# Summing gathered expert rows by token in rotating column groups, with the dots' rows in PSUM

**Profiler page.** How to read it: one execution, slowest core, us unless ns; L and a number is a source line. 1 busy time by engine, 2 the same in 40 slices (tenths; PEclk the granted TensorE clock), 3 DMA queues, 4 the chain that set the end, 5 groups by cost and what they waited for, 6 DMA issues and landing times.

```text
span 1870.9 us, 14659 instructions
## 1 busy us (share of the span) xinstructions
PE 1479.4 (79%) x4385; PEld 628.6 (34%) x4385; DVE 1055.4 (56%) x2681; ACT 373.1 (20%) x891; POOL 1212.5 (65%) x1291
## 2 busy tenths in 40 slices
PE   8974887879599677768986677799777777777789
PEld 4553563423144222223432222244222222222233
DVE  4945414866948954445698444448954445444430
ACT  2233231022122111111221111112221111111111
POOL 0007500587776777777677777777777777777763
PEclk9987689899799999999998999999899999999999
DMA  8026071789998999999989999999999999999996
GB/s 325 30 70 165 27 304 50 261 309 338 355 345 328 345 365 409 382 372 411 407 325 337 369 408 408 408 410 347 352 360 410 409 410 410 409 410 409 409 394 229
DMA packets 171054, 618.34 MB, mean 331 GB/s; under 512 B 19728, under 2 KB 25184, under 8 KB 169984
## 3 DMA queue, kind: packets, MB, share of 16 engines
q0 software_dynamic: 156928, 571.18, 79.7%
q1 hardware_dynamic: 14048, 46.22, 7.3%
HBM read 610.52 MB, written 5.19 MB: 329 GB/s over the span
## 4 chain that ended last, share of the span: by engine, by line
POOL 25%; PE 19%; DVE 16%; DMA 14%; issue 9%; ACT 1%; DVEq 0%
PE sb_peer_acc L1546 15%; POOL sb_peer_U L1186 14%; DMA sb_kept_V<-peer_v,sb_kept_expert 13%; POOL sb_kept_V L1195 12%; DVE sb_peer_U L1352 4%; PE sb_peer_pq L1471 3%; DVE sb_peer_hot L1287 1%; DVE sb_peer_f L1290 1%; DVE sb_peer_idx L1239 1%; DVE sb_peer_idx L1231 1%; DVE sb_peer_left L1232 1%; DMA sb_peer_U<-peer_u,sb_kept_expert 1%; DVE sb_peer_val L1236 1%; DVE sb_peer_hot L1289 1%; DMA sb_peer_U<-peer_u,sb_peer_es 1%
## 5 line engine op out<-in xcount | busy, mean ns | idle before, releaser
L1546 PE MATMUL sb_peer_acc<-sb_kept_V,sb_peer_dg 128*128 128x512 f32 (+1 forms) x2176 | 1049.5, 617 | 308.1 <-DMA sb_kept_V<-peer_v,sb_kept_expert 212.6
L1352 DVE CUSTOM_DVE_ANT_0 sb_peer_U<-sb_peer_U,sb_rows_xn 128x1024 f32<-128x1024 f32 x512 | 619.8, 1224 | 545.6 <-DMA sb_peer_U<-peer_u,sb_kept_expert 538.7
L1546 PEld LDWEIGHTS sb_peer_acc<-sb_kept_V,sb_peer_dg 128*128 128x128 f32 (+1 forms) x2176 | 379.1, 188 | 954.4 <-issue 500.1
L1186 POOL DMA_INDIRECT sb_peer_U<-peer_u,sb_kept_expert x512 | 531.1, 1037 | 184.4 <-issue 151.1
L1195 POOL DMA_INDIRECT sb_kept_V<-peer_v,sb_kept_expert x512 | 538.8, 1052 | 170.1 <-issue 105.4
L1428 ACT ACTIVATE sb_peer_dg<-sb_kept_ident,sb_peer_wt 128x128 f32<-128x128 f32 (+1 forms) x544 | 210.8, 395 | 1064.7 <-PE sb_peer_acc L1546 832.6
L1186 POOL DMA_INDIRECT sb_peer_U<-peer_u,sb_peer_es x32 | 39.8, 1243 | 127.0 <-DVE sb_peer_es L1291 105.5
L1471 PE MATMUL sb_peer_pq<-sb_rows_wq,sb_peer_xnT 128*128 128x512 f32 x256 | 115.5, 605 | 1.1 <-ACT sb_peer_xnT L1380 1.1
L626 POOL MEMSET sb_rows_wq<- 16x4096 f32 x1 | 3.5, 3506 | 117.1 <-POOLq L161 117.1
L463 PE MATMUL sb_proj_pz<-sb_proj_w_in,sb_proj_xT 128*128 128x512 f32 (+1 forms) x192 | 72.4, 539 | 7.9 <-DVE sb_proj_xT L292 7.9
L1471 PEld LDWEIGHTS sb_peer_pq<-sb_rows_wq,sb_peer_xnT 128*128 128x128 f32 x256 | 49.5, 194 | 64.7 <-issue 63.1
(11 more groups left out here) (259 smaller groups left out, 989.7 us busy)
## 6 DMA issues: line engine op xcount, KB each, us to landing
sb_peer_U<-peer_u,sb_kept_expert POOLq DMA_INDIRECT x512, 6.6
sb_kept_V<-peer_v,sb_kept_expert POOLq DMA_INDIRECT x512, 6.6
sb_proj_w_in<-w_in SPq DMA_DIRECT2D x8, 640.0 KB, 10.8
sb_kept_V<-w_out SPq DMA_DIRECT2D x1, 4096.0 KB, 15.4
sb_proj_xT<-xT SPq DMA_DIRECT2D x8, 272.0 KB, 9.7
sb_proj_x<-x_tok SPq DMA_DIRECT2D x4, 512.0 KB, 12.4
sb_proj_w_mem<-w_mem SPq DMA_DIRECT2D x1, 2048.0 KB, 19.7
sb_blend_MT<-sb_rows_wq SPq DMA_DIRECT2D x8, 256.0 KB, 10.0
```

Of the source, the lines that this page charges most:

```text
L1186: pool.indirect_dma_start(U[:, n % RU, :], None, d["peer_u"], bass.IndirectOffsetOnAxis(ap=rows(n), axis=0)).then_inc(s_u[n % RU], 16)
L1352: dve.tensor_tensor_reduce(U[:, n % RU, :], U[:, n % RU, :], x, 1.0, 0.0, ALU.mult, ALU.add, a[:, g % 2, n % GRP:n % GRP + 1]).then_inc(s_ ...
L1546: mm = pe.matmul(acc[:r, c, :], dg[:, n % RD, 0:r], V[:, n % RV, c * 512:(c + 1) * 512], start=(s == 0), stop=(s == count[k] - 1))
```

**Old kernel.**

| what | value |
|---|---|
| median of three runs | 1873.16 us (1870.47 to 1877.69) |
| profiled execution | 1872.7 us, span 1870.9 us |
| PE, DVE, POOL busy | 79%, 56%, 65% of the span |
| sums, L1546 | 2176 instructions, 617 ns each on average |
| dots, L1352 | 1224 ns, and 82 ns to read the accumulator |
| sum read from PSUM and added, L1322, 128 x 1024 | 1218 ns |
| gathers of U and V, L1186 and L1195 | 512 each for the prompt, 32 each for the sample rows |
| first U gather; first V gather of prompt rows (step 66) | 323.9 us; 490.9 us |

**Reference program.**

```python
s1 = einsum('chd,kd->chk', q[:, :, 0], k1);  s2 = einsum('chd,kd->chk', q[:, :, 1], k2)
v1, i1 = top_k(s1, 16);  v2, i2 = top_k(s2, 16)
sc, ci = top_k((v1[..., :, None] + v2[..., None, :]).reshape(c, 8, 256), 16)
expert = take(i1, ci // 16) * 128 + take(i2, ci % 16)
gate = softmax(sc)
a = einsum('chkd,cd->chk', u_tab[expert], xc)
wgt = gate * gelu(a)
y = einsum('chk,chkd->cd', wgt, v_tab[expert])
```

**Patch.** V gathers of the prompt tiles go by token: one gather takes the 128 expert rows of one token, so that TensorE sums over the partitions, with a stationary of 32 columns in which one column holds the token's weights and the rest is zero. Tokens of four column groups take turns. For that, the expert numbers and the weights of a tile are transposed on TensorE once they are all known, and V runs 130 steps behind U (34 for the sample rows, as before). ScalarE writes four tokens' weight columns at once in place of four diagonals. The normalised rows of the tile in work are copied into PSUM, and the dots read them there. The next tiles' query parts stand 24 steps apart.

```diff
-        LAG = 34
-        WEIGH = LAG - 1
-        ROWS_OUT, QTURN, QUERY_OUT, SCORE, EXPS, ROUTE, GATES = 3, 4, 7, 8, 22, 50, 62
-        query = {(1, b): 8 * (b - 1) for b in range(1, 4)}
-        query.update({(k, b): first[k - 1] + 6 + 8 * b for k in range(2, NT) for b in range(4)})
+        LAG, LAGV = 34, SLOTS + 2
+        WEIGH = GRP + 2
+        ROWS_OUT, QTURN, QUERY_OUT, SCORE, ROUTE, EXPS, GATES = 3, 4, 6, 7, 14, 16, 24
+        EXPERTS_TURN, EXPERTS_OUT = 18, 20
+        query = {(1, b): 34 + 8 * (b - 1) for b in range(1, 4)}
+        query.update({(2, b): 62 + 24 * b for b in range(4)})
+        query.update({(k, b): first[k - 1] + 10 + 24 * b for k in range(3, NT) for b in range(4)})
...
+                    if 0 <= n - LAG < first[1]:
+                        m = n - LAG
...
+                    if n - LAGV >= first[1]:
+                        m = n - LAGV
+                        k, s = steps[m]
+                        if s == 0:
+                            pool.wait_ge(s_ee, k)
+                        pool.wait_ge(s_mm, m - RV + 1)
+                        t = s % 4 * NSMP + s // 4
+                        pool.indirect_dma_start(V[:, m % RV, :], None, d["peer_v"],
+                                                bass.IndirectOffsetOnAxis(ap=eT[:, k - 1, t:t + 1], axis=0)).then_inc(s_v[m % RV], 16)
...
-                    dve.tensor_tensor_reduce(U[:, n % RU, :], U[:, n % RU, :], x, 1.0, 0.0, ALU.mult, ALU.add,
+                        dve.tensor_tensor_reduce(U[:, n % RU, :], U[:, n % RU, :], xps[:, :], 1.0, 0.0, ALU.mult, ALU.add,
                                                  a[:, g % 2, n % GRP:n % GRP + 1]).then_inc(s_dot, 1)
...
+                def rows_to_psum(k):
+                    if k:
+                        act.wait_ge(s_dot, first[k])
+                        act.wait_ge(s_xn, k + 1)
+                    else:
+                        act.wait_ge(s_xs, 64)
+                    act.activation(xps[:, :], K.xn[:, order[k], :] if k else xs[:, :], ACT.Copy).then_inc(s_xp, 1)
...
-                    dst, src = (dg[:, n % RD, :], K.ident[:, :]) if k else (dg[:, n % RD, 0:NSMP], ident4[:, :])
-                    act.activation(dst, src, ACT.Copy, scale=wt[:, g % 2, n % GRP:n % GRP + 1]).then_inc(s_dg, 1)
+                    m = n - LAGV
+                    if first[1] <= m < NS and m % 4 == 0:
+                        k, s = steps[m]
+                        v = (m - first[1]) // 4
+                        if v >= RW:
+                            act.wait_ge(s_mm, first[1] + 4 * (v - RW + 1))
+                        act.activation(spot[:, v % RW, :, NSMP - 1], wT[:, k % 2, :].rearrange("p (j r) -> p j r", r=NSMP)[:, :, s // 4],
+                                       ACT.Copy).then_inc(s_spot, 1)
...
+                def turn_weights(k):
+                    pe.wait_ge(s_wt, first[k + 1] // GRP)
+                    if k + 1 < NT:
+                        pe.wait_ge(s_sr, part(k + 1, 2) + 1)
+                    pe.transpose(psc[:, 0, 0:P], wt[:, k % 2, :], K.ident[:, :]).then_inc(s_wx, 1)
...
+                def add_token(m):
+                    k, s = steps[m]
+                    v, r, j = (m - first[1]) // 4, s // 4, s % 4
+                    if s == 0:
+                        pe.wait_ge(s_y, k)
+                    if j == 0:
+                        pe.wait_ge(s_spot, v + 1)
+                    pe.wait_ge(s_v[m % RV], 16 * (m // RV + 1))
+                    for c in range(2):
+                        mm = pe.matmul(acc[j * NSMP:(j + 1) * NSMP, c, :], spot[:, v % RW, j, NSMP - 1 - r:2 * NSMP - 1 - r],
+                                       V[:, m % RV, c * 512:(c + 1) * 512], start=(r == 0), stop=(r == NSMP - 1))
+                    mm.then_inc(s_mm, 1)
```

More of the change, by code:

```diff
@@ L1056, in experts @@
     with Stage(nc, "peer") as S:
-        RU, RV, RD = 7, 8, 4
+        RU, RV, RD, RW = 7, 8, 4, 2
         GRP = TOPK
@@ L1066, in experts @@
         V, wo, g2, keys, iotaf, ident4 = K.V, K.wo, K.g2, K.keys, K.iota, K.ident4
-        dg = S.sb("dg", [P, RD, P])
+        dg = S.sb("dg", [P, RD, NSMP])
         a = S.sb("a", [P, 2, GRP])
         ga = S.sb("ga", [P, 2, GRP])
-        wt = S.sb("wt", [P, 2, GRP])
+        wt = S.sb("wt", [P, 2, SLOTS])
+        wT = S.sb("wT", [P, 2, P])
+        ef = S.sb("ef", [P, 2, SLOTS])
+        eT = S.sb("eT", [P, NT - 1, P], U32)
+        spot = S.sb("spot", [P, RW, 4, 2 * NSMP - 1])
         xs = S.sb("xs", [P, D])
@@ L1105, in experts @@
         pq = S.ps("pq", [P, 2, 512])
-        psc = S.ps("psc", [P, 4, 512])
+        psc = S.ps("psc", [P, 2, 512])
+        xps = S.ps("xps", [P, D])
         s_om = S.sem("out_summed")
@@ L1113, in experts @@
         s_xs = S.sem("sample_rows_spread")
+        s_xp = S.sem("rows_in_psum")
         s_xt = S.sem("rows_turned")
@@ L1135, in experts @@
         s_ch = S.sem("dve_chain")
-        LAG = 34
-        WEIGH = LAG - 1
-        TURN_OUT = 2
-        ROWS_OUT, QTURN, QUERY_OUT, SCORE, EXPS, ROUTE, GATES = 3, 4, 7, 8, 22, 50, 62
-        query = {(1, b): 8 * (b - 1) for b in range(1, 4)}
-        query.update({(k, b): first[k - 1] + 6 + 8 * b for k in range(2, NT) for b in range(4)})
+        s_et = S.sem("experts_turned")
+        s_ee = S.sem("experts_by_token")
+        s_wx = S.sem("weights_turned")
+        s_we = S.sem("weights_by_token")
+        s_zero = S.sem("spots_zeroed")
+        s_spot = S.sem("spots")
+        LAG, LAGV = 34, SLOTS + 2
+        WEIGH = GRP + 2
+        TURN, TURN_OUT = -4, -2
+        ROWS_OUT, QTURN, QUERY_OUT, SCORE, ROUTE, EXPS, GATES = 3, 4, 6, 7, 14, 16, 24
[3 more added lines that the diff above has]
+        query.update({(k, b): first[k - 1] + 10 + 24 * b for k in range(3, NT) for b in range(4)})
         ROUTE0, GATES0 = 16, 24
-        RESIDUAL, LAST_NORM = (26, 30, 34), 3
-        RESULT = LAG + 2
+        RESIDUAL = (26, 30, 34)
+        NSTEP = NS + LAGV
         def due(n, behind):
             return [kb for kb, at in query.items() if at + behind == n]
-        out_banks = [acc[:, :, :], acc[:, :, :], acc[:, :, :], psc[:, 2:4, :], psc[:, 0:2, :]]
+        out_banks = [acc[:, :, :], acc[:, :, :], acc[:, :, :], psc[:, :, :], acc[:, :, :]]
         with S.block() as block:
@@ L1173, in _ @@
             def _(pool):
[L1175 to L1179, removed]
+                for n in range(NSTEP):
                     if n < NS:
@@ L1185, in _ @@
                             pool.wait_ge(s_dot, n - RU + 1)
+                        row = K.expert[:, order[k], s:s + 1] if k else es[:, s:s + 1]
                         pool.indirect_dma_start(U[:, n % RU, :], None, d["peer_u"],
-                                                bass.IndirectOffsetOnAxis(ap=rows(n), axis=0)).then_inc(s_u[n % RU], 16)
-                    m = n - LAG
-                    if m >= 0:
+                                                bass.IndirectOffsetOnAxis(ap=row, axis=0)).then_inc(s_u[n % RU], 16)
+                    if 0 <= n - LAG < first[1]:
+                        m = n - LAG
                         if m == 0:
@@ L1195, in _ @@
                         pool.indirect_dma_start(V[:, m % RV, :], None, d["peer_v"],
-                                                bass.IndirectOffsetOnAxis(ap=rows(m), axis=0)).then_inc(s_v[m % RV], 16)
+                                                bass.IndirectOffsetOnAxis(ap=es[:, m:m + 1], axis=0)).then_inc(s_v[m % RV], 16)
+                    if n - LAGV >= first[1]:
[7 more added lines that the diff above has]
+                                                bass.IndirectOffsetOnAxis(ap=eT[:, k - 1, t:t + 1], axis=0)).then_inc(s_v[m % RV], 16)
             @block.vector
@@ L1225, in best @@
                     dve.wait_ge(s_sc, n + 1)
-                    sc = [psc[:r, b, m * P:(m + 1) * P] for m in range(4)]
+                    sc = [psc[:r, b % 2, m * P:(m + 1) * P] for m in range(4)]
                     for m in range(4):
@@ L1290, in numbers, with experts_by_token @@
                         step(dve.tensor_reduce(F[e], hot[:r, 0:n, :], AX.X, ALU.add))
+                    if k:
+                        if k >= 3 and b == 0:
+                            dve.wait_ge(s_et, k - 2)
+                        dve.scalar_tensor_tensor(ef[:, k % 2, b * n:(b + 1) * n], F[0], float(PK), F[1], ALU.mult, ALU.add)
                     dve.scalar_tensor_tensor(K.expert[:r, order[k], b * n:(b + 1) * n] if k else es[:, :], F[0], float(PK), F[1], ALU.mult, ALU.add).then_inc(s_id, 1)
+                def experts_by_token(k):
+                    dve.wait_ge(s_et, k)
+                    dve.tensor_copy(eT[:, k - 1, :], psc[:, 1, 0:P]).then_inc(s_ee, 1)
                 def gates(k, b):
@@ L1313, in weights @@
                     dve.wait_ge(s_ga, g + 1)
-                    if g >= 2:
-                        dve.wait_ge(s_dg, GRP * (g - 1))
-                    tt(wt[:, g % 2, :], ga[:, g % 2, :], gate, ALU.mult).then_inc(s_wt, 1)
```

(115 more changed lines are left out.)

**After the run.** Run time went down by 0.66%.

The kernel with the change takes 1861.55 us (median of four runs, 1859.01 to 1864.2), 0.9934 of the time before, with a 95% interval of 0.991 to 0.9958: 12 us faster, just under half of what was forecast. The profiled execution took 1859.01 us, its span is 1857.2 us.

What follows compares the result with a forecast made beforehand. Gathers at 1.28 us bound the kernel: step 66 at 491 us, 182 us without V, 1144 us of gathers, about 20 for routings, 8 for sum and store, 2 for span make 1847 us; predicted 1848, range 1822 to 1882.

Steps and rivals of the forecast that it cites:

- the term put at nothing: In the dots: reading one operand from PSUM was taken as neutral, with no time gained or lost.
- PSUM as a source is neutral: In the dots: reading the normalised rows from PSUM changes nothing; a dot stays at 1.31 us.
- TensorE's sharing and routings in a run make the loss in the bursts, spacing removes it: In bursts of four routings (366 and 335 GB/s): routings 24 steps apart, a routing and 24 dots fitting into 61 us.
- The rotation makes TensorE fast enough for an end of V alone: At the end: TensorE well under 1.28 us a step instead of 1.72, so V gathers run at the DMA's pace.
- The stretch without V takes 182 us: Steps 66 to 162: VectorE is the limit, 96 dots of 1.31 us plus four routings of 14 us, 182 us.
- Eight later routings cost 1 to 4 us each, about 20 us: After 673 us: eight routings still drain the seven U buffers, 1 to 4 us each, about 20 us.
- the forecast sum of 1847 us: Whole kernel: 1817 us through the gathers, about 20 for routings, about 8 for last sum and store, 2 for span.
- the last sum and store: After the last gather, at the kernel's end: the final sum and store add about 8 us.

**Why the forecast had the direction, half of the size and the wrong reason.**

**The cause.** The kernel is faster because the dots read one operand in PSUM. With two operands in SBUF a gather issue on GpSimd that meets dots takes up to 2 us instead of 0.95 us, and behind a routing, where dots run back to back, the gathers then fall behind the DMA. It is not only there: the steps from 162 to 190, with no routing among them, took 78 us before and 72 us with the PSUM source alone. The PSUM source put alone into the kernel before gave 1844.6 us (0.9867 of before, 26 us less). The whole change gave 1861.6 us (0.9934), so the summing by token and the order that comes with it cost 13 to 17 us beside the PSUM source (by the ratios, by the times); without it, with the dots' rows in SBUF, that order took 1932.3 us, 3.1% more than before. So the forecast direction came out right by luck: it rested on the order of the work, which alone makes the kernel slower, and the gain came from the term put at nothing. The Trainium skill, "SBUF — State Buffer", section "Who interferes with whom", says that a VectorE instruction with two SBUF inputs contends with a GpSimd instruction that reads SBUF, and one with at most one SBUF input, outside the two-port modes, does not. The traces agree, the row numbers of a gather lying in SBUF: up to 2 us beside dots of two SBUF operands, at most 0.962 us for the prompt tiles' U gathers beside dots with one in PSUM.

**"PSUM as a source is neutral": wrong, the step that failed first.** It was judged by the dot's own time, which indeed stays (1224 and 1219 ns). The cost lay with the neighbour: the mean issue fell from 1037 and 1052 ns to 948 and 949 ns.

**"TensorE's sharing and routings in a run make the loss in the bursts, spacing removes it": wrong on the spacing.** The bursts are the stretches before in which four routings follow each other and the gathers fall to 335 and 366 GB/s. With the routings back at eight steps apart the changed kernel took 1862.8 us, 1 us more. With the PSUM source alone and the routings still in a run, 26 us were gained. The 50 steps around one such run (from the dot of step 220 to that of step 270) took 143 us before and 136 us with the PSUM source alone, against 128 us at full pace (2.56 us a step): the PSUM source takes back about half of that burst's loss. How much TensorE's share of the bursts cost by itself was not measured apart.

**"The rotation makes TensorE fast enough for an end of V alone": right.** With tokens of four column groups in turn, that end runs at 407 GB/s; with 32 steps in a row in one group it ran at 322 GB/s, 1.72 us a step, and the kernel took 1915.2 us, 54 us more. But the old end cost less than this suggests: it had 35 steps of TensorE alone (60.3 us); the new order has 130 V gathers alone and so needs the rotation not to lose. The Trainium skill, "TensorE: Matmul & The Clock Gate", section "Why this matters for your kernels", says that matmuls with a small M (the columns of the stationary, 32 here) run at the same time when the output of each lands in a column group of its own. The trace agrees with 125 gathers against 99 in the same 170 us.

**"The stretch without V takes 182 us": right in size (188 us), by another path.** In the stretch, steps 66 to 162, only U is gathered. The forecast had dots 1.31 us apart; behind a routing they run 1.14 us apart, and further on 1.28 us apart, as the gathers come. GpSimd issues them 1.25 us apart (96 x 1.25 = 120 us), and its five waits through routings add 66 us. Three routings moved out of the stretch gave back 28 to 32 us (1829.8 us).

**"Eight later routings cost 1 to 4 us each, about 20 us": mis-sized, the term that takes most from the forecast gain.** GpSimd waits 4.0 to 8.3 us in each, 44 us in all, because seven U buffers don't last through a routing, and the gathers from 669 us on took 38 us more than at full pace. With eight U buffers in place of seven the kernel took 1832.6 us, 29 us less, about 22 us of it in this part.

**The sum.** Against the forecast sum of 1847 us the routings and the other losses after 669 us were 18 us dearer, the stretch without V 6 us, and the last sum and store 2 us cheaper. The shorter issues brought step 66 10 us earlier, at 481 us; with the dots' rows put back in SBUF it stood at 490 us, about where it was before (491 us). That makes 1847 + 18 + 6 - 2 - 10 = 1859 us, the profiled execution's time.

**What to carry to other kernels.**

Where GpSimd issues gathers beside VectorE, look at the longest issue and what VectorE runs at that moment, not at VectorE's own time: an operand moved from SBUF to PSUM left a dot as long as it was and took 26 us off the kernel. When a reordering splits two interleaved streams into a stretch of one, a mixed stretch and a stretch of the other, price each end by its own limit, and keep long pieces of VectorE work out of the stretch in which only VectorE's stream runs. A buffer ring has to last as long as the longest piece of work that stops its reader: here one more buffer was worth 29 us, and seven of the eight later routings still outlasted it.

**What the runs showed of the hardware that was not expected.**

- A gather issue grows from 0.94 or 0.95 us to up to 2 us (2.18 us once) when it meets dots that read two SBUF operands, and the dots do not slow down (1224 against 1219 ns).
- Dots of 1.22 us, each followed by 0.08 us for the accumulator, start 1.14 us apart when nothing else holds them, so the records of neighbours overlap.
- The rotation overlaps neighbouring steps although the passes of a step share a group: with V alone, 125 gathers were issued in 170 us with it and 99 without it.
